# The last stage of a mixture-of-experts block on four sets of buffers, joined to the experts without a barrier

## The diff under test

The number of buffers of the last stage becomes `NF = 4`, for `yy`, `x1t` and `ft` with their semaphores. The barrier `phase(2)` is gone with its drains, and so is the separate pool of the last stage's tensors: they are placed by hand. `modv` and the four `x1t` lie in the six pieces of `kept[0]`, the slot into which weights are loaded; each is free when the last unit's copy of that piece is made. SP loads the vectors and the x1 tiles 0 to 3 there, behind a wait for `copied[i]` each. `yy` lies where the last unit's gate and up weights were, `ft` where the token and result buffers of the experts were. The wait for the four `y_out` moves from GpSimd to SP, behind those loads and ahead of the first y load; all that is written later in these places depends on a y tile. Arithmetic and its order on each engine are the same.

```diff
+NF = 4
...
-        def phase(n):
-            arrive(pe, act, dve, pool, sp)
-            go_on(n, pe, act, dve, pool, sp)
...
+            modv = at("modv", [128, 2, D], F32, AT_Y)
+            x1t = [at(f"x1t{j}", [128, D], F32, AT_Y + 16384 + 8192 * j) for j in range(NF)]
+            yy = [at(f"yy{j}", [128, 2, D], BF16, AT_H1 + 8192 * j) for j in range(NF)]
+            ft = [at(f"ft{j}", [128, D], F32, AT_H1 + 32768 + 8192 * j) for j in range(NF)]
+            squares = at("squares", [128, D], BF16, AT_ADA)
...
                 for u in (NU - 2, NU - 1):
                     pool_out(u)
-                for j in range(NY):
-                    pool.wait_ge(y_out[j], 16 * len(range(j, NU, NY)))
...
                 sp.dma_start(out=gate2[:], in_=modr_d[5].partition_broadcast(128)).then_inc(gate2_in, 16)
+                for i in range(2):
+                    sp.wait_ge(copied[i], NU - NSU)
+                    sp.dma_start(out=modv[:, i, :], in_=modr_d[6 + i].partition_broadcast(128)).then_inc(mod_in, 16)
+                for ti in range(NF):
+                    sp.wait_ge(copied[2 + ti], NU - NSU)
+                    sp_x1(ti)
+                for j in range(NY):
+                    sp.wait_ge(y_out[j], 16 * len(range(j, NU, NY)))
+
+            def sp_x1(ti):
+                sp.dma_start(out=x1t[ti % NF][:], in_=x1_d[ti * 128:(ti + 1) * 128, :]).then_inc(x1_full[ti % NF], 16)
...
             pe_moe()
-            phase(2)
...
             def sp_end():
-                for j in range(2):
-                    sp.dma_start(out=modv[:, j, :], in_=modr_d[6 + j].partition_broadcast(128)).then_inc(mod_in, 16)
                 for ti in range(NT):
-                    j = ti % 2
-                    if ti >= 2:
-                        sp.wait_ge(pair_done, 4 * (ti - 1))
-                    sp.dma_start(out=yy[j][:].rearrange("p k d -> p (k d)"),
-                                 in_=y_d.rearrange("(t k) d -> t (k d)", k=2)[ti * 128:(ti + 1) * 128, :]).then_inc(yy_full[j], 16)
-                    if ti >= 2:
-                        sp.wait_ge(summed, 4 * (ti - 1))
-                    sp.dma_start(out=x1t[j][:], in_=x1_d[ti * 128:(ti + 1) * 128, :]).then_inc(x1_full[j], 16)
+                    if ti >= NF:
+                        sp.wait_ge(pair_done, 4 * (ti - NF + 1))
+                    sp.dma_start(out=yy[ti % NF][:].rearrange("p k d -> p (k d)"),
+                                 in_=y_d.rearrange("(t k) d -> t (k d)", k=2)[ti * 128:(ti + 1) * 128, :]).then_inc(yy_full[ti % NF], 16)
+                    if ti >= NF:
+                        sp.wait_ge(summed, 4 * (ti - NF + 1))
+                        sp_x1(ti)
...
             def dve_sum(ti):
-                j = ti % 2
-                dve.wait_ge(x1_full[j], 16 * (ti // 2 + 1))
-                if ti >= 2:
-                    dve.wait_ge(out_done[j], 16 * (ti // 2))
+                j = ti % NF
+                dve.wait_ge(x1_full[j], 16 * (ti // NF + 1))
+                if ti >= NF:
+                    dve.wait_ge(out_done[j], 16 * (ti // NF))
```

More of the change, by code:

```diff
@@ L249, in build @@
         y_out = [sem(f"y_out{j}") for j in range(NY)]
-        mod_in, yy_full, x1_full = sem("mod_in"), [sem(f"yy_full{j}") for j in range(2)], [sem(f"x1_full{j}") for j in range(2)]
+        mod_in, yy_full, x1_full = sem("mod_in"), [sem(f"yy_full{j}") for j in range(NF)], [sem(f"x1_full{j}") for j in range(NF)]
         pair_done, summed, f_squared, f_meaned, f_rooted, f_ready = (
             sem(n) for n in ("pair_done", "summed", "f_squared", "f_meaned", "f_rooted", "f_ready"))
-        out_done = [sem(f"out_done{j}") for j in range(2)]
+        out_done = [sem(f"out_done{j}") for j in range(NF)]
         chained = Count()
@@ L1054, in build @@
             psA = ps[2][:].bitcast(BF16)
+            modv = at("modv", [128, 2, D], F32, AT_Y)
[3 more added lines that the diff above has]
+            squares = at("squares", [128, D], BF16, AT_ADA)
+            shfb, gvfb = modv[:, 0, :], modv[:, 1, :]
             def home_of(u, i):
@@ L1308, in pool_end @@
                     pool.wait_ge(f_ready, ti + 1)
-                    pool.dma_start(out=out_d[ti * 128:(ti + 1) * 128, :], in_=ft[ti % 2][:]).then_inc(out_done[ti % 2], 16)
-                for j in range(2):
-                    pool.wait_ge(out_done[j], 16 * NT // 2)
+                    pool.dma_start(out=out_d[ti * 128:(ti + 1) * 128, :], in_=ft[ti % NF][:]).then_inc(out_done[ti % NF], 16)
+                for j in range(NF):
+                    pool.wait_ge(out_done[j], 16 * NT // NF)
             def act_end():
                 for ti in range(NT):
-                    j = ti % 2
+                    j = ti % NF
                     act.wait_ge(summed, 4 * (ti + 1))
@@ L1318, in act_end @@
                         act.wait_ge(f_squared, ti)
-                    act.activation(out=junk[:], in_=ft[j][:], func=AF.Square, accum_out=ssum[:, 2, ti:ti + 1]).then_inc(f_squared, 1)
+                    act.activation(out=squares[:], in_=ft[j][:], func=AF.Square, accum_out=ssum[:, 2, ti:ti + 1]).then_inc(f_squared, 1)
                     act.wait_ge(f_meaned, ti + 1)
@@ L1350, in pe_end @@
                 for ti in range(NT):
-                    j = ti % 2
-                    pe.wait_ge(yy_full[j], 16 * (ti // 2 + 1))
+                    j = ti % NF
+                    pe.wait_ge(yy_full[j], 16 * (ti // NF + 1))
                     for o in range(4):
```

## The computation

```python
y = yb.reshape(n_pad, d) * buf_gate[:, None].astype(h.dtype)
out = jnp.zeros((t, d), h.dtype).at[buf_tok].add(y)
...
x = x + gate2[:, None, :] * ffn
shift_f, scale_f = jnp.split(c_act @ w_ada_final + b_ada_final, 2, axis=-1)
return modulate(rms_norm(x, norm_f_g), shift_f, scale_f)
```

## Baseline

| | us |
|---|---|
| median of 3 runs | 2865.26 |
| lowest, highest | 2864.76, 2877.34 |
| profiled execution | 2881.91 |
| its span, slowest core (1) | 2880.0 |
| its spans, all cores | 2837.1 to 2880.0 |

### One profiled run, no edit

How to read it: one execution, slowest core, us unless ns; L and a number is a source line. 1 busy time by engine, 2 the same in 40 slices (tenths; PEclk the granted TensorE clock), 3 DMA queues, 4 the chain that set the end, 5 groups by cost and what they waited for, 6 DMA issues and landing times.

```text
span 2880.0 us, 27887 instructions; the slowest of 8 cores (2837.1 to 2880.0 us)
## 1 busy us (share of the span) xinstructions
PE 1931.2 (67%) x9672; PEld 847.9 (29%) x9672; DVE 1294.8 (45%) x1742; ACT 438.7 (15%) x568; POOL 732.7 (25%) x705
## 2 busy tenths in 40 slices
PE   0248999999999880866765666665766666665321
PEld 0023444444444440332322322232322222222000
DVE  0135544333358776144543434444444534444455
ACT  1123111000012221211110111110111111111111
POOL 0000000000000112344642435343534443332000
PEclk9668999999999995888886778787878888888555
DMA  9894766867767875998799887888889897882664
GB/s 183 181 222 104 127 130 118 157 127 141 131 184 204 176 161 103 185 170 154 144 163 184 154 151 129 161 147 153 148 150 164 149 167 143 162 144 66 253 253 168
DMA packets 117190, 454.39 MB, mean 158 GB/s; under 512 B 51880, under 2 KB 54312, under 8 KB 70336
## 3 DMA queue, kind: packets, MB, share of 16 engines
q0 software_dynamic: 92560, 348.67, 67.2%
q1 hardware_dynamic: 24496, 103.94, 10.9%
HBM read 1098.49 MB, written 77.71 MB: 408 GB/s over the span
## 4 chain that ended last, share of the span: by engine, by line
DMA 41%; PE 32%; DVE 13%; issue 5%; POOL 2%; another core or an unknown queue 2%; SPq 2%; ACT 1%; POOLq 1%; DVEq 0%; ACTq 0%
PE ps L921 23%; DMA w<-w_gate_up,widx 22%; DMA w<-w_down,widx 9%; DVE w L1168 5%; PE ps L1238 4%; DMA wa<-w_ada 3%; PE ps L1260 3%; DMA out<-ft 2%; DMA x_scr<-xb 2%; DMA xb<-x 1%; DVE ysb L1185 1%; DVE ft L1345 1%; POOL w L1086 1%; DVE ft L1347 1%
## 5 line engine op out<-in xcount | busy, mean ns | idle before, releaser
L1238 PE MATMUL ps<-w,hgT 128*128 128x512 bf16 x2112 | 633.4, 463 | 329.9 <-DVE w L1168 326.6
L1168 DVE COPY w<-w 128x4096 bf16<-128x4096 bf16 x360 | 430.5, 1228 | 570.8 <-DMA w<-w_gate_up,widx 439.0
L1086 POOL DMA_INDIRECT w<-w_gate_up,widx x240 | 291.2, 1213 | 617.6 <-DVE w L1168 562.1
L1238 PEld LDWEIGHTS ps<-w,hgT 128*128 128x128 bf16 x2112 | 225.5, 112 | 705.1 <-issue 561.7
L1260 PE MATMUL ps<-w,aT 128*128 128x512 bf16 x1056 | 280.3, 421 | 152.1 <-DVE w L1168 90.4
L921 PE MATMUL ps<-h,wc 128*128 128x512 bf16 x1536 | 336.5, 379 | 0.0
L1185 DVE SCALAR_TENSOR_TENSOR ysb<-ps,tk,gate 128x512 bf16<-128x512 f32 x264 | 187.1, 744 | 141.6 <-PE ps L1260 77.1
L921 PE MATMUL ps<-wo,yT 128*128 128x512 bf16 x1024 | 230.9, 385 | 1.2 <-DVE yT L678 1.2
L921 PEld LDWEIGHTS ps<-h,wc 128*128 128x128 bf16 x1536 | 147.9, 98 | 186.3 <-issue 11.9
L1260 PEld LDWEIGHTS ps<-w,aT 128*128 128x128 bf16 x1056 | 106.3, 106 | 296.4 <-issue 213.1
L403 POOL DMA_DIRECT2D wa<-w_ada x64 | 35.5, 556 | 568.0 <-PE ps L881 568.0
(11 more groups left out here) (174 smaller groups left out, 1561.6 us busy)
## 6 DMA issues: line engine op xcount, KB each, us to landing
wa<-w_ada POOLq DMA_DIRECT2D x64, 1024.0 KB, 10.0
xb<-x SPq DMA_DIRECT2D x16, 1024.0 KB, 11.4
x_scr<-xb SPq DMA_DIRECT2D x16, 1024.0 KB, 9.5
yy<-y_scr SPq DMA_DIRECT2D x16, 1024.0 KB, 7.6
x1t<-x_scr SPq DMA_DIRECT2D x16, 1024.0 KB, 5.6
out<-ft POOLq DMA_DIRECT2D x16, 1024.0 KB, 4.4
wc<-w_c POOLq DMA_DIRECT2D x8, 1536.0 KB, 12.6
w<-w_gate_up POOLq DMA_DIRECT2D x12, 1024.0 KB, 25.7
```

The source lines that it names most:

```text
L1086: pool.indirect_dma_start(out=kept[0][i][:, :], out_offset=None, in_=rows, in_offset=bass.IndirectOffsetOnAxis(ap=widx[:, u - NSU, i:i + 1 ...
L1168: dve.tensor_copy(out=home_of(u, i)[:], in_=kept[0][i][:]).then_inc(copied[i], 1)
L1238: m = pe.matmul(ps[half][:], lhsT=hgT[u % 2][:, 4 * i + k, :], rhs=w[:, k, half * DE:(half + 1) * DE], start=(i == 0 and k == 0), stop=(i ...
```

## Measured

Run time went down by 2.8%.

The changed kernel takes 2784.8 us (median of 5 runs, 2869.7 for the kernel before beside it). The ratio is 0.9716, with a 95% interval of 0.9692 to 0.9740. Two more comparisons on other chips gave 0.9690 (0.9675 to 0.9706) and 0.9730 (0.9707 to 0.9752). That is 77 to 89 us gained, 83 on average; the prediction said 95 and 2770. The time is inside the range and 15 us above the predicted value, in the field of the first rival (2778 to 2787); 4.4 of the 15 are the kernel before, which has 2869.7 here and 2865.3 in the prediction. A few runs in which one die ran at a lower clock are left out of all ratios.

The account below looks back on a forecast made before the run. The last stage was taken as bound by a circle of two result buffers, VectorE waiting for its own store. Terms: -99 + 3 (transfers) + 1 (early loads) = -95, from 2865.3 to 2770 us; range 2755 to 2798.

Parts of the forecast that it names:

- the first rival: Last stage: transfers become the bound, +11 to +20 us in place of +3, 2778 to 2787 us; chance 0.24.
- The start: Hand-over to the last stage: no drain, y tile 0 first, vectors and x1 already in; VectorE's first sum 19.6 us earlier.
- the store wait: Rounds of the last stage: VectorE's wait for a result buffer's store, 77.0 us in 14 of 16 tiles, goes.
- A round: VectorE's work per row tile in the last stage: 7.81 us, with a gap of 0.1 taken as 7.9.
- the transfer term: Last stage: lateness of transfers before VectorE's last sum, taken as +3 us; nothing at 350 GB/s and above.
- the cushion: Last stage: loads run up to four tiles ahead and x1 starts with four tiles loaded, easing the need for bandwidth.
- between the two: Last stage's rate: 28 loads to 16 stores, placed between load stretches (averages 301, 322 GB/s) and load against store (434, 426).
- the 43.0 MB: Bytes to pass before VectorE's last sum: 16 y and 12 x1 tiles, some 13 stores; in 123 us, 350 GB/s.
- The cushion of stores: Result buffers: needed again some three rounds or 23 us after the store's issue, against 4.4 us landing; no waits return.
- The third rival: Last stage: stores take over 23 us under load, each round waits again, only the start is gained, 2845 us; chance 0.04.
- The early loads: End of the experts: vectors and x1 loads may delay the last two w_down transfers; +1 us, bounds -1 and +10.

Follow-up runs that it names:

- half of y: Changed kernel with half of each y load left out, PE adding the one loaded expert row twice; ratio 0.9665 beside 0.9690, stage 139.9 us.

## Looking back

### Why the prediction was off by 15 us

4.4 of the 15 us are the kernel before (2869.7 against 2865.3). The rest is a smaller gain. By the prediction's own steps, from the last scatter's issue:

| step | predicted | measured |
|---|---|---|
| y load behind the scatter | 2.2 | 2.3 |
| first sum behind the scatter | 9.0 | 9.8 |
| first sum to end, VectorE alone | 134.2 | 130.9 (half of y) |
| wait for stores | 0 | 0 |
| transfers | +3 | +10.2 (141.1 less 130.9) |
| stage in all | 146.2 | 150.9 |
| experts' end | +1 | +2.2, +3.0, +2.3 |

*The start and the store wait* came as said: the barrier put back costs 10.7 us, two result buffers 72.7. Core 1, however, from which the gain of 19.6 was taken, had a long start, 28.5 us against a mean of 26.5, and the longest stage, 242.4 against 239.9. The text carried core 1's gain to the median whole; with the mean it would have been 2.5 us less.

*A round* is 7.72 us, not 7.9, since the next sum begins without the gap that I added. That is most of the 3.3 us in the other direction.

*The step that failed is the size of the transfer term.* Its mechanism was there, as the first rival described it: rounds at VectorE's own pace, then longer ones with waits for x1 once the cushion is gone. The forecast was that VectorE's own work bounds the stage throughout; in tiles 8 to 13 it waits for x1 instead. The term was put at +3 because a rate near 350 was read into "between the two" rows of 322 and 430. Measured are 312 to 345 per core with both of a pair in the stage, 328 on average. The rows of 860 together were two cores of which one loaded and one stored; the mix of 28 loads to 16 stores came out near the load end. And VectorE was quicker than assumed, so the 43.0 MB were wanted in about 120 us, 358 GB/s. At 328 they need 131, some 10.5 late, against 10.2 measured.

The Trainium skill (HBM Reference, Specifications) gives about 358 for each of two streaming cores; an estimate by that figure has nothing late. The trace stands below it, at 328, and the measured rate decides.

That the time fell into the first rival's field of 2778 to 2787 is in part luck: its term was to be 11 to 20 and was 10.2, and 4.4 us of the kernel before and 2.5 us of core 1's longer start and stage came on top.

*The cushion of stores* was counted wrong: "some three rounds or 23 us" from a store to the next use of its buffer are two rounds, 15.5 us, as the kernel with three buffers showed for one buffer less. The longest store landing in the changed kernel is 13.4 us, so nothing was lost, but the margin is 2 us and not 10. The third rival was nearer than its 0.04.

*The early loads* cost twice the 1 us given, inside the bounds: the last w_down transfers carry nothing and still land late.

Stage and experts' end together give 86.8 us for the first comparison. The three ratios give 81.5, 88.9 and 77.2 of 2869.7, 2866.2 and 2861.0. The rest, up to 10 us in one of them, is not explained: which core is last and when its experts end varies from run to run, and an interval of 0.2% is 6 us. Whether the early loads of one core also slow a neighbour that is still at its experts was not tried.

No version that computes the same beat the changed kernel. The three that shift or add to its early loads stand at 166.8, 169.1 and 171.1 by the table, against a mean of 166.6.

### What to carry to other kernels

Count the buffers of a ring by the order of the engine that fills it: an engine that works one tile ahead gets a result buffer back one round sooner than its number says, and a store's landing has to fit into that at the loaded rate, not the idle one. When a wait is taken away, work out the bytes that must pass before the last use, and divide by the rate of a stretch with the same mix of loads and stores and the neighbour core active. Transfers moved ahead of a stage are free only until something small, even an empty DMA, has to land behind them.

### What the hardware showed that I had not expected

GpSimd's drain behind its last indirect scatter took 8.96 us although that scatter had landed, and without it nothing else waited in its place.

A DMA without rows takes its turn among the others: the last scatter completed within 2.3 us with the queues empty, and only after 9.4 us with 3.2 MB of loads still to pass.

Two cores of a pair share a limit that depends on direction. Alone core 0 moved 428 GB/s. With both mostly loading, cores 0 and 1 had 603 and 644 together; in the stage's mix the four windows of cores 4 and 5 had 674, 675, 628 and 695; one loading while the other stored had 860, in a window of only 2 us. Inside one round it shows too. Cores 2 and 3 issue their stores at 2653.5 and 2652.9, and their windows (core 2, then core 3) are:

```profile
2651.00:2656.00 5.00, 2.29 (x6) 0.75 (x7) 4.59 (x7) 0.48 (x2) 0.53 (x1) 0.68 1.01 403
2656.00:2661.00 5.00, 1.29 (x4) 0.15 (x1) 4.95 (x3) 1.66 (x2) 0.00 (x0) 0.50 0.99 306
```

```profile
2651.00:2656.00 5.00, 2.95 (x8) 1.00 (x8) 4.57 (x8) 1.15 (x2) 0.53 (x1) 0.55 1.02 390
2656.00:2661.00 5.00, 0.84 (x3) 0.14 (x2) 4.96 (x4) 0.99 (x2) 0.10 (x1) 0.50 0.94 331
```

Together 793 with the stores, 637 behind them. That the limit belongs to the pair and not to the chip is seen in the kernel before. Cores 2 to 7 had all asked for their first y tile by 2639.3, and core 0 still had 428 in 2646 to 2650; it fell to 318 when core 1 began. Each core's time counts from its own first instruction, so windows of two cores agree in time only about as well as this fall and that beginning do, some 2 us.

With the engines at full share a store of 1 MB landed in 12.0 us instead of 4.4, and a load, several of which stand in one queue, in 27.
